# A backbone step on one core: the adaLN weight product moved from inside a head's recurrence to behind it

### Which function is being tuned?

```python
def modulation(cvec, w_ada, b_ada):
    m = jax.nn.silu(cvec) @ w_ada + b_ada          # (1024) @ (1024, 6144)
    return jnp.split(m, 6, axis=-1)

def hgrn2_mixer(u, w_in, lb, onorm_g, w_out, s0):
    q, inp, zf, zb, g = jnp.split(u @ w_in, 5, axis=-1)
    ...
    logf = jnp.log(lbd + (1.0 - lbd) * jax.nn.sigmoid(z))
    k = (1.0 - lbd) * jax.nn.sigmoid(-z)
    o, s_fin = hgrn2_chunk_scan(bidir(q, q), k, bidir(inp, inp), logf, s0)
    # S_t = diag(f_t) S_{t-1} + k_t v_t^T,  o_t = S_t^T q_t, both directions
    ...
```

### What does the change do?

`ada_block` is taken from its place between level 6 and the transposes and put behind the head's last output product, after `o_done` is signalled; it writes bank 6 instead of bank 5, and ScalarE's copy reads bank 6. TensorE's wait for `free_b` in front of the block goes. GpSimd's addition of `kd` for the next head now waits for this head's `o_done`; before, it was made as soon as GpSimd was done with level 6.

```diff
@@ def scan (TensorE)
                     if following and n < LEVELS - 1:
                         following(n + 1)
 
-                pe.wait_ge(hg["free_b"], (h + 1) * PAIRED)
-                ada_block(b, turn + 1, 5)
                 pe.wait_ge(hg["qa_f"], h * 8 + 8)
                 pe.wait_ge(hg["qa_b"], h * 8 + 8)
                 need(pe, 0, "mod_cols", h + 4)
@@
                     last = mm(to, HG["qab"][:, here], sbk, start=False, stop=True)
                 last.then_inc(hg["o_done"], 1)
+
+                ada_block(b, turn + 1, 6)
 
@@ def rest_out (ScalarE)
                 A(HG["kbT"][:, :, :], bank[6][:, :], ACT.Copy).then_inc(hg["kbT_ready"], 1)
-                raw_out(0, HG["raw"], b, 5, b, turn + 2, h + 3)
+                raw_out(0, HG["raw"], b, 6, b, turn + 2, h + 3)
@@ def scan (GpSimd)
                 q, fb, kb = HG["q"][:, b, :], HG["fb"][:, b, :], HG["kb"][:, b, :]
-                if h > 0:
-                    pool.wait_ge(hg["lev_f"], (h - 1) * 8 + 1)
+                pool.wait_ge(hg["o_done"], h)
                 pool.wait_ge(hg["zb_ready"], h + 1)
                 g.tensor_tensor(HG["kd"][:, :], HG["kf"][:, b, :], kb, ALU.add).then_inc(hg["kd"], 1)
-                pool.wait_ge(hg["o_done"], h)
                 g.tensor_tensor(HG["qab"][:, :], q, fb, ALU.mult).then_inc(hg["qa_b"], 1)
```

### What does the profiler show before the change?

One profiled execution on the slowest core, in us unless ns is written; L12 is line 12 of the kernel. 1 busy time (PEld: TensorE's weight loads), 2 busy tenths in 40 slices (PEclk: granted clock), 3 DMA queues, 4 the chain that ended last, 5 costly groups with the idle time before them and its releaser, 6 DMA issues.

```text
span 1220.7 us, 20053 instructions
## 1 busy us (share of the span) xinstructions
PE 1133.2 (93%) x8612; PEld 676.2 (55%) x8612; DVE 432.9 (35%) x1108; ACT 224.3 (18%) x523; POOL 133.5 (11%) x219
## 2 busy tenths in 40 slices
PE   4999999997999899999897999989989899999885
PEld 1666666664444766666653444435545766666552
DVE  2155565655513430000004654317843510000007
ACT  2211111001211321111010311126622311011010
POOL 0344344433000000000004000000000000000012
PEclk9999999999999999999999999999989999999998
DMA  9975354438930378999999732246741279999993
GB/s 348 302 257 166 89 158 120 139 140 282 373 137 1 139 275 349 425 425 426 425 425 402 275 107 100 86 155 237 257 197 70 97 312 424 427 425 425 427 422 143
DMA packets 97601, 317.08 MB, mean 260 GB/s; under 512 B 3792, under 2 KB 38912, under 8 KB 81120
## 3 DMA queue, kind: packets, MB, share of 16 engines
q1 hardware_dynamic: 90160, 298.05, 63.7%
q10 hardware_dynamic: 5248, 10.97, 2.3%
q0 software_dynamic: 2096, 6.67, 1.5%
HBM read 304.67 MB, written 11.01 MB: 259 GB/s over the span
## 4 chain that ended last, share of the span: by engine, by line
PE 54%; issue 30%; DMA 10%; DVE 4%; ACT 1%; POOL 0%; SPq 0%; DVEq 0%; POOLq 0%; ACTq 0%
PE bank L790 11%; PE bank L984 10%; PE bank L672 7%; PE bank L477 4%; PE bank L799 4%; PE bank L688 3%; PE bank L582 3%; DMA ring<-in_moe_w_down 3%; DMA ring<-in_moe_w_up 3%; PE bank L661 3%; DMA ring<-in_w_ada 3%; PE bank L815 2%; DMA ring<-expert_rows,moe_row 1%; PE bank L561 1%; PE bank L568 1%
## 5 line engine op out<-in xcount | busy, mean ns | idle before, releaser
L672 PE MATMUL bank<-ring,xn 128*64 128x256 f32 x1536 | 174.3, 385 | 11.8 <-DMA ring<-in_moe_w_up 9.0
L672 PEld LDWEIGHTS bank<-ring,xn 128*64 128x64 f32 x1536 | 111.6, 139 | 76.9 <-issue 11.7
L790 PE MATMUL bank<-uT,ring 128*128 128x384 f32 x384 | 135.1, 496 | 0.0
L984 PE MATMUL bank<-ring,uT 128*128 128x512 f32 x288 | 126.4, 594 | 1.6 <-issue 1.3
L1667 DVE TENSOR_TENSOR moe_hh<-xn,bank 128x256 f32<-128x256 f32 x32 | 13.5, 421 | 307.9 <-ACT xn L1164 307.8
L661 PE MATMUL bank<-moe_g,moe_h 128*128 128x128 f32 x768 | 93.6, 280 | 0.0
L661 PEld LDWEIGHTS bank<-moe_g,moe_h 128*128 128x128 f32 x768 | 89.9, 195 | 5.4 <-issue 5.4
L790 PEld LDWEIGHTS bank<-uT,ring 128*128 128x128 f32 x384 | 69.2, 190 | 42.7 <-issue 2.5
L2035 POOL TENSOR_TENSOR moe_flag<-con 128x1 f32<-128x1 f32 x2 | 0.4, 193 | 844.9 <-DMA expert_rows<-xn 844.9
L984 PEld LDWEIGHTS bank<-ring,uT 128*128 128x128 f32 x288 | 53.6, 190 | 65.6 <-issue 65.6
L688 PE MATMUL bank<-ring,xn 128*64 128x512 f32 x384 | 85.0, 595 | 2.1 <-DMA ring<-in_moe_w_down 2.1
(11 more groups left out here) (269 smaller groups left out, 1295.6 us busy)
## 6 DMA issues: line engine op xcount, KB each, us to landing
ring<-in_w_ada SPq DMA_DIRECT2D x24, 2048.0 KB, 10.3
ring<-in_moe_w_gate SPq DMA_DIRECT2D x24, 2048.0 KB, 18.0
ring<-in_moe_w_up SPq DMA_DIRECT2D x24, 2048.0 KB, 22.3
ring<-in_moe_w_down SPq DMA_DIRECT2D x24, 2048.0 KB, 27.3
ring<-in_hgrn_w_in SPq DMA_DIRECT2D x32, 512.0 KB, 7.2
moe_ring<-in_moe_w_gate SPq DMA_DIRECT2D x8, 2048.0 KB, 22.4
moe_ring<-in_moe_w_up SPq DMA_DIRECT2D x8, 2048.0 KB, 24.1
moe_ring<-in_moe_w_down SPq DMA_DIRECT2D x8, 2048.0 KB, 21.1
```

Of the source, the lines that this page charges most:

```text
L672: last = mm(bank[2 + e][64 * g:64 * g + 64, 256 * part:256 * part + 256], m["xe"][:, k, 64 * e:64 * e + 64], cols(slot)[:, k, 256 * g:256 ...
L790: last = mm(to[:, 0:TOK], w[:, k, f, :], uT[:, k, :], start=(k == 0), stop=(k == KC - 1))
L984: last = mm(bank[b % 2][:, :], uT[:, k, t * P:(t + 1) * P], cols(slot)[:, k, :], start=(k == 0), stop=(k == KC - 1))
```

### How fast was the old version?

| | before |
|---|---|
| median of 3 runs | 1222.48 us (1222.35 to 1225.86) |
| profiled execution: its time, its span | 1222.48 us, 1220.7 us |
| mean granted TensorE clock | 0.983 |
| busy: TensorE, VectorE, ScalarE, GpSimd | 93%, 35%, 18%, 11% |
| chain that ended last: TensorE, issue, DMA | 54%, 30%, 10% |
| TensorE products with `w_ada` (L477), all 24 blocks | 51.6 us |

### What happened to the run time?

Slower: a run takes 0.94% more time than it did.

| | before | after |
|---|---|---|
| median | 1222.76 us (1222.35 to 1225.86, 4 runs) | 1236.64 us (1233.75 to 1239.68, 4 runs) |
| ratio to before, 95% interval | | 1.0094 (1.0065 to 1.0122) |
| profiled execution: its time, its span | 1222.48 us, 1220.7 us | 1235.03 us, 1233.2 us |
| TensorE's matmuls, busy | 1133.2 us | 1132.9 us |

The changed kernel is slower by about 0.9%: 11.5 us by the ratio (7.9 to 14.9 us by its interval), 13.9 us between the medians, 12.5 us between the spans. The median is that of four executions; nine of the changed kernel are on record, from 1231.42 to 1239.68 us with a median of 1235.03 us, so the size of the loss is known to a few microseconds only. TensorE's work is the same.

The account below looks back on a forecast made before the run. TensorE was taken to bound the heads; six boundaries of 1.9 us plus 0.2 us gave some 11.5 us, with later stages starting as much later. It predicted 1234 us, between 1228 and 1237.5 us.

Parts of the forecast that it names:

- TensorE sets the length of a head: In the heads: TensorE is busy 31.77 of 31.80 us, so the change is worth the idle time it makes or removes.
- 1.5 us of new idle time of TensorE before the transposes: After level 6: TensorE has nothing to issue until `kb` is rescaled, 1.5 us; the transposes gain only some 0.25 us.
- GpSimd's late sum `kd` for the next head hidden behind the block: Behind `o_done`: the block's 1.92 us on TensorE hides GpSimd's `kd` of 1.00 us.
- About 0.4 us more for the turn of the block: Early in the next head: the turn waits for ScalarE's 0.59 us copy, with only 0.40 us of `kd` products between.
- The boundary into the last head gives its loss back: Into the last head: the loss of about 1.9 us is returned, as TensorE already waits 2.44 us for a transfer.
- Plus 0.2 us for the end of the last head: At the last head's end: the block partly fills a wait; with the transposes' gain in the last two heads, plus 0.2 us.
- The rival, that the expert stage's transfers take the delay up: Expert stage: transfers, not TensorE, set its end and do not move, so time stays 1222.5 us; chance of the same 0.05.

Follow-up runs that it names:

- the block made twice: The changed kernel with the product with `w_ada` made a second time, result unused, between level 6 and the transposes (bank 5): 1236.40 us, ratio to before 1.0123.
- `kd` late alone: The kernel before with only GpSimd's addition of `kd` moved after `o_done`, the block staying in its old place: 1227.79 us, ratio to before 1.0051.
- the turn later: The changed kernel with the block's turn behind the next head's first fill part, and VectorE taking the diagonal product before the turned columns: 1231.89 us, ratio to before 1.0073.
- `kd` early again: The changed kernel with GpSimd adding `kd` for the next head early, as before the change; block still behind `o_done`: 1236.35 us, ratio to before 1.0115.

### Why was the prediction right, and the term that was too small?

**Main cause.** The product with `w_ada` used to run between level 6 and the transposes, while TensorE had to wait for GpSimd's last rescaling of `kb` (the backward k) in any case. Behind the head's output there was no gap, so there it lengthens the head, and the old gap stands open. In the changed kernel TensorE waits 1.55 us before the transposes of each of the eight heads, 12.4 us in all. With the block made once more in the old place, its 16 matmuls, 1.80 us of work, lengthened a head by 0.25 us: in the old place the block cost almost nothing. The time went from 1222.76 to 1236.64 us, ratio 1.0094 (1.0065 to 1.0122); 1234 us was forecast, within 1228 to 1237.5.

**TensorE sets the length of a head: held.** It was busy 31.77 of 31.80 us of a head before, and its work stayed (31.74 us) while the head grew to 33.86. With all of its time taken, a new wait of it is a loss of the same size.

**1.5 us of new idle time of TensorE before the transposes: held.** 1.55 us was measured, from the end of level 6 to the end of `kb` plus a handover of 0.10 us.

**GpSimd's late sum `kd` for the next head hidden behind the block: held.** With `kd` put early again in the changed kernel the time stayed at 1236.35 us and a head at 33.86. Late with the block in its old place, `kd` cost 1.24 us a head (ratio to before 1.0051, 1.0033 to 1.0068).

**About 0.4 us more for the turn of the block, TensorE's transposes of ScalarE's copy of it, which must wait for that copy: held, a little small.** The wait was 0.53 us, and with the turn moved behind the next head's first projection products a head took 0.57 us less. A boundary thus lost 2.05 us, where 1.9 was forecast.

**The boundary into the last head gives its loss back, as TensorE waits for a transfer there: held, in the one execution that was profiled.** The wait, 2.44 us before, went; from the seventh head's end to the eighth's it is 29.85 us, against 29.88 before. It need not hold in every execution: with `kd` put early again in the changed kernel, which left the earlier heads the same to 0.02 us, the last head took 31.24 us, with no wait for a transfer of `w_ada` left in it and a mean granted clock of 0.86 against 0.94.

**Plus 0.2 us for the end of the last head, with what the transposes gain in two heads: too small.** That term measured +1.2 us: -0.32 us inside the first head, which the six boundaries leave out, -0.03 us for the last, and +1.55 us from the last head's end to the next stage's first matmul (3.68 us against 2.13). The forecast took the block to fill part of TensorE's wait of 1.73 us there. It filled 1.24 of it; but the turn stands right behind the block at that place, with no product between, and waits 0.72 us for the copy, and that lengthened the path.

**The sum.** Six boundaries of 2.05 us and 1.2 us make 13.5 us, where some 11.5 was forecast: 0.9 us of the difference are the boundaries and 1.0 the end. The spans of the two profiled executions differ by 12.5 us only, because the first head began 1.33 us earlier in the changed one and the stages behind the heads added 0.3 us. That the forecast comes so near to the 12.5 is in part luck, as it foresaw neither the earlier start nor the longer end. The start does not go with the block's place, as far as one execution each shows: the first `kd` starts at 52.67 us in the kernel before and at 52.5 with the block made twice, but at 51.3 with `kd` late alone, where the block stays.

**The rival, that the expert stage's transfers take the delay up: it did not happen.** The lag was 12.17 us at the first matmul behind the heads and 12.5 us at the end. The first load into the experts' own ring was issued at 311.03 us before and at 323.32 after, so the transfers moved with the heads, and TensorE's longest group of waits behind the heads, for transfers of `w_up`, is 9.0 us in both kernels.

### What carries over to other kernels?

In a queue that runs in a fixed order, a block of independent work is worth what it hides: look in the trace for what its engine would wait for if the block were not there, before moving it. The same 16 matmuls cost 0.25 us in front of a result that another engine was still making, and 1.74 us where no wait stood (from the start of the last output product to the `kd` products, 154.97 to 157.03 us, 2.06 us, against 152.52 to 152.84, 0.32 us). If such a block has to move, put some other work between it and the first reader of its copy.

### What did the runs show of the hardware that was not expected?

GpSimd's product `qab` of 128x384 took 1.00 us before and 1.34 us in the changed kernel. There it runs from 156.40 us, beside VectorE's product of two tiles (156.33 to 156.88); before, the two overlapped by 0.10 us. It cost nothing, as `qab` was not waited for. In the experiments it took 1.34 to 1.35 us wherever it started beside that product (the block made twice, `kd` late alone, the turn later), and 1.00 us with `kd` early again, where it started ahead of it. The Trainium skill ("GPSIMD Engine Reference", 1. Specifications) says that GpSimd shares its SBUF interfaces with VectorE and contends with VectorE instructions that have two SBUF inputs; these times agree with that, but no run here takes VectorE's product away alone.

In the last head of the changed kernel the granted clock fell, in the view of busy time by engine (stretch, length, busy time of PE, PEld, DVE, ACT and POOL, then the granted clock, the share of the DMA engines and GB/s):

```profile
300.00:303.00 3.00, 1.45 (x53) 1.04 (x52) 2.88 (x8) 0.14 (x1) 1.63 (x4) 1.00 1.05 393
303.00:306.00 3.00, 1.80 (x54) 0.96 (x57) 2.84 (x9) 0.00 (x0) 2.15 (x6) 0.71 1.05 388
306.00:309.00 3.00, 2.77 (x64) 1.03 (x56) 0.62 (x3) 0.60 (x1) 0.39 (x2) 0.72 1.00 368
```

Part of 303 to 309 us ran at 1.2 GHz instead of 2.4, after a stretch in which TensorE was busy for 1.45 of 3 us, and the `w_ada` block in it took 3.17 us instead of 1.92. In the kernel before the clock stayed at 1.00 through its last head, although TensorE was busy for 1.23 to 1.9 us in several stretches of 3 us there. The clock fell in the last head of all four experiments too, where its mean was 0.94 (block made twice), 0.86 (`kd` early again), 0.95 (`kd` late alone) and 0.80 (turn later), and these heads took 30.43 to 32.29 us against 29.88 before. What set it off is not shown. In the profiled execution of the changed kernel it explains none of the difference: at the next `w_ada` block, at 311.82 us, TensorE still waited 0.44 us for a transfer (the last one of `w_ada` ahead of that block was issued at 299.54 us, before the clock fell), and the head took as long as before. What it adds in other executions of the changed kernel is not shown.
